# A two-layer hybrid decoder step: output projection started over seven y tiles, swapped token halves in the second up projection, and more products of ones

### What does this kernel compute?

```python
def swiglu(x, w_up, w_down):
    a, u = jnp.split(x @ w_up, 2, axis=-1)             # 1024 -> 2 x 2816
    return (jax.nn.silu(a) * u) @ w_down
def merge(y_a, y_b, ga, gb, p):
    return (jax.nn.sigmoid(ga) * y_a + jax.nn.sigmoid(gb) * y_b) @ p['w_o']
def layer(x, p, mixer):
    x = post_norm(x, 0.5 * swiglu(x, p['ffn1_up'], p['ffn1_down']), ...)    # post_norm: layer norm of DN_ALPHA * x + sub
    parts = split_in(x @ p['w_in'] + p['b_in'])
    y, state = mixer(parts, p)                         # mLSTM and MLA, then merge
    x = post_norm(x, y, ...)
    x = post_norm(x, 0.5 * swiglu(x, p['ffn2_up'], p['ffn2_down']), ...)
    return x, state
```

### What does the change do?

It has these parts, in both layers:

- The first two tiles of the output projection are multiplied over y tiles 0 to 6 before the wait for y tile 7, and over tile 7 behind it.
- In the second up projection (`f_` is 1) the two token halves change roles in the scheme of seven products. The difference that then depends on the first half alone, and three of the four first weight sums, are made inside the norm before it, between the centring of the second half and the wait for its deviation; ScalarE rounds that difference there too. The order of the remaining first differences, sums and lo parts on VectorE and ScalarE is changed, and the first two pairs are taken out of the loop.
- The transposes of the convolution state in the input projection move from before tile 3 to behind tile 5, and the wait for their copy to the second product after them.
- Products of ones (`keep_warm`) are added ahead of seven waits, and four existing bursts of them grow.

```diff
 # TensorE
 def skewed(l, m, tiles):            # input projection and second up projection; hf is the token half
...
+                    keep_warm(hf, 14)
                     for kt in range(KT):
                         pe.wait_ge(xl_made, made + hf * KT + kt + 1)
...
 def pair_groups(i, par, first):
...
-                        pe.wait_ge(x_diff, ff * 8 + {Q2: 4, Q3: 5, Q1: 7, A22: 8}[r])
+                        pe.wait_ge(x_diff, ff * 8 + {Q2: 4 + f, Q3: 5 + f, Q1: 7, A22: 8}[r])
...
-                    t1, t2 = half(0), half(1)
+                    t1, t2 = half(1), half(0)
...
 # end of ffn, f is 1 in the second
                 if f:
-                    keep_warm(0, 12)
+                    keep_warm(0, 36)
                     mean(m, 1)
-                    keep_warm(0, 20)
+                    keep_warm(0, 40)
                     part_sums(m, 1)
                     keep_warm(0, 4)
                     variance(m, 1)
-                    keep_warm(0, 20)
+                    keep_warm(0, 36)
...
 # mlstm, behind the chunk loop
+                keep_warm(6, 26)
                 pe.wait_ge(ch_done, l * NCH + NCH)
...
+                keep_warm(6, 10)
                 pe.wait_ge(n_made, l + 1)
...
                         keep_warm(1, 12, 256)
+                    if b == DEC:
+                        keep_warm(1, 8, 256)
                     if b:
                         pe.wait_ge(c_new, l * DEC + b)
...
 def mla_prompt(l):
+                keep_warm(0, 48)
                 pe.wait_ge(hal_made, l * HA + HA)
...
-                keep_warm(6, 20)
+                keep_warm(6, 40)
                 pe.wait_ge(rms_norm, l * 5 + 5)
...
 # input projection
-                    if tile == 3:
-                        pe.wait_ge(st_loaded, (l + 1) * 48)
-                        pe.sem_inc(waited, 1)
-                        for i in range(2 * HA):
-                            ins = turn(ps[:, 7, i * 24:(i + 1) * 24], conv_in[:, i * P:(i + 1) * P], ident[0:24, 0:24])
-                        ins.then_inc(convst_turned, 1)
-                        pe.wait_ge(convst_read, l + 1)
...
+                pe.wait_ge(st_loaded, (l + 1) * 48)
+                pe.wait_ge(proj_read, l * PROJ + 4 + 4)
+                pe.sem_inc(waited, 1)
+                for i in range(2 * HA):
+                    ins = turn(ps[:, 7, i * 24:(i + 1) * 24], conv_in[:, i * P:(i + 1) * P], ident[0:24, 0:24])
+                ins.then_inc(convst_turned, 1)
                 with pe.Fori(0, 3) as i:
                     for j in range(4):
+                        if j == 1:
+                            pe.wait_ge(convst_read, l + 1)
...
 # output projection
                 pe.wait_ge(g_sig, l * 16 + 16 + 2)
+                for j in range(2):
+                    pe.wait_ge(res_done, l * 24 + 8 + j + 1)
+                    ready(l, B_WO + j)
+                    product(j, B_WO + j, KT - 1, P, YY, True, False, x_all=None if j else l * 8 + 8, made=yl_made)
+                pe.wait_ge(yl_made, l * 8 + 8)
                 pe.wait_ge(g_mul, l * 16 + 16 + 2)
                 pe.sem_inc(waited, 1)
-                for j in range(KT - 2):
+                for j in range(2):
+                    product(j, B_WO + j, 1, P, YY, False, True, k0=KT - 1, off=(KT - 1) * P).then_inc(w_used, 1)
+                for j in range(2, KT - 2):
                     pe.wait_ge(res_done, l * 24 + 8 + j + 1)
                     ready(l, B_WO + j)
-                    product(j % 2, B_WO + j, KT, P, YY, True, True, x_all=l * 8 + 8 if j == 0 else None, made=yl_made).then_inc(w_used, 1)
+                    product(j % 2, B_WO + j, KT, P, YY, True, True).then_inc(w_used, 1)
...
 # ScalarE, norm: deviation of the half hf
                     f(sq_t[:, 0, half(hf)], ps[:, 6 + hf, 0:HT], ACT.Copy).then_inc(squared, 1)
+                    if k == 1 and hf:
+                        act.wait_ge(x_diff, l * 16 + 8 + 1)
+                        f(t_hi[:, 2], t_raw[:, 2], ACT.Copy).then_inc(xd_hi, 1)
                     act.wait_ge(var_acc, m * 4 + hf * 2 + 2)
...
 # VectorE, norm, behind center(1)
+                if k == 1:
+                    dve.wait_ge(normed, m * X_TILES + KT)
+                    step.wait()
+                    diff_t3().then_inc(x_diff, 1)
+                    for r in (Q1, Q3, Q2):
+                        quarter_sum(l, 1, refill, r, 0, 0, 1)
                 dve.wait_ge(std_made, m * 2 + 2)
                 dve.wait_ge(centered, m * X_TILES + 2 * KT)
                 scaled(1, 0, KT)
...
 # VectorE, ffn: first differences, sums and lo parts
+                if f_:
+                    diff_made(2, diff_t1())
+                    diff_made(3, diff_t2())
+                    first_prod(0)
+                    diff_made(4, diff_t4())
+                    half_lo(A11, 0, 0, 0)
+                    diff_lo(2, 1)
+                    half_lo(Q2, 0, 0, 0)
+                    diff_lo(1, 2)
+                    half_lo(Q3, 0, 0, 0)
+                    diff_lo(3, 0)
+                    half_lo(Q1, 0, 0, 0)
+                    quarter_sum(l, f_, k_up, Q4, 0, 0, 1)
+                    first_prod(1)
+                    half_lo(A12, 0, 0, 0)
+                else:
+                    for r in (Q1, Q3, Q2, Q4):
+                        quarter_sum(l, f_, k_up, r, 0, 0, 1)
+                    diff_made(1, diff_t1())
+                    diff_made(2, diff_t2())
+                    half_lo(A11, 0, 0, 0)
+                    diff_made(3, diff_t3())
...
```

More of the change, by code:

```diff
@@ L1506, in silu, with copied @@
                     f(two(tmp[:, j, :]), pair(2 * j), ACT.Silu).then_inc(up_read, 1)
[L1508 to L1520, removed]
+                def copied(b):
+                    f(outs[:, O_M1, :], ps[:, b, 0:HT], ACT.Copy).then_inc(up_read, 1)
+                if f_:
+                    silu(0)
+                    first_hi(A11)
+                    diff_hi(3, 1)
+                    first_hi(Q2)
+                    diff_hi(2, 0)
+                    first_hi(Q3)
+                    first_hi(Q1)
+                    diff_hi(4, 3)
+                    silu(1)
+                    first_hi(A12)
+                    act.wait_ge(w_used, l * B_ALL + k_up + 4 + A11 + 1 + SLOTS)
+                    copied(0)
+                    first_hi(A22)
+                    first_hi(Q4)
+                else:
+                    diff_hi(2, 1)
+                    first_hi(A11)
+                    first_hi(Q2)
+                    silu(0)
+                    diff_hi(3, 2)
+                    first_hi(Q3)
+                    first_hi(Q1)
+                    diff_hi(3, 0)
+                    silu(1)
+                    first_hi(A12)
+                    first_hi(A22)
+                    diff_hi(6, 3)
+                    first_hi(Q4)
                 def group_done(r, i, par):
@@ L1529, in next_hi @@
                         half_hi(r, p + 1, 1 - par, i + par + 1, 4 + p * GROUPS + r + 1)
-                    group_done(A11, i, par)
-                    f(outs[:, O_M1, :], ps[:, b, 0:HT], ACT.Copy).then_inc(up_read, 1)
+                    if not (f_ and isinstance(i, int) and p == 0):
+                        group_done(A11, i, par)
+                        copied(b)
                     for r in (A11, Q2, Q3, Q1):
@@ L1550, in down_hi @@
                     f(w_hi[:, k % SLOTS, :], w_raw[:, k % SLOTS, :], ACT.Copy).then_inc(hi_made, 1)
-                with act.Fori(0, PAIRS // 2 - 1) as i:
+                if f_:
+                    pair_act(0, 0)
+                    pair_act(0, 1)
+                with act.Fori(f_, PAIRS // 2 - 1) as i:
                     for par in range(2):
@@ L1599, in in_projection @@
                     f(two(dst), pair(tile % 4, QK_DIM if tile == 5 else P), ACT.Identity, bias=bias).then_inc(proj_read, 1)
-                    if tile == 2:
-                        act.wait_ge(convst_turned, l + 1)
-                        f(win[:, :, :, 0:3], ps[:, 7, 0:192].rearrange("p (c b j) -> p c b j", c=2 * HA, j=3), ACT.Copy).then_inc(convst_read, 1)
+                act.wait_ge(convst_turned, l + 1)
+                f(win[:, :, :, 0:3], ps[:, 7, 0:192].rearrange("p (c b j) -> p c b j", c=2 * HA, j=3), ACT.Copy).then_inc(convst_read, 1)
                 act.wait_ge(proj_read, l * PROJ + 6 + 4)
@@ L1930, in half, with quarter_sum, diff_t3 @@
                 return slice(hf * HT, (hf + 1) * HT)
+            t1, t2 = half(1), half(0)
+            def quarter_sum(l, f_, k_up, r, p, par, n):
+                a12, a22, q1, q2, q3, q4 = [raw_half(p, par, r_) for r_ in (A12, A22, Q1, Q2, Q3, Q4)]
+                done = l * (8 * PAIRS) + f_ * (4 * PAIRS) + p * 4
+                if r == Q1:
+                    for s in (2 * par, 2 * par + 1):
+                        dve.wait_ge(raw_loaded[s], l * (16 * SLOT_DMAS[s]) + n * 16 + 16 * dmas_through(k_up + s))
+                    v.tensor_tensor(q1, q3, a22, ALU.add).then_inc(q_summed, 1)
+                if r == Q3:
```

(66 more changed lines are left out.)

### What does the profiler show before the change?

One profiled execution on the slowest core, in us unless ns is written; L12 is line 12 of the kernel. 1 busy time (PEld: TensorE's weight loads), 2 busy tenths in 40 slices (PEclk: granted clock), 3 DMA queues, 4 the chain that ended last, 5 costly groups with the idle time before them and its releaser, 6 DMA issues.

```text
span 3198.1 us, 71420 instructions
## 1 busy us (share of the span) xinstructions
PE 3029.2 (95%) x26734; PEld 2841.9 (89%) x26734; DVE 1929.0 (60%) x3312; ACT 1309.2 (41%) x2281; POOL 137.3 (4%) x170
## 2 busy tenths in 40 slices
PE   7999999989999998999999999998999999999997
PEld 7999999767778988999899999996777799999996
DVE  7996354456334458995489944535653344699934
ACT  3554243244344325453345523333434433354514
POOL 0000000000330000000000000000013200000000
PEclk9999999889999999999999999997999999999998
DMA  5333231112562322334223332302135433123331
GB/s 125 96 105 104 75 86 44 40 30 90 194 225 66 92 80 67 100 93 112 77 68 105 102 92 58 106 18 55 29 138 209 154 91 100 53 80 105 103 96 54
DMA packets 443382, 297.27 MB, mean 93 GB/s; under 512 B 24327, under 2 KB 430571, under 8 KB 434985
## 3 DMA queue, kind: packets, MB, share of 16 engines
q1 hardware_dynamic: 430265, 217.05, 24.6%
q0 software_dynamic: 12928, 77.64, 6.5%
HBM read 286.44 MB, written 8.34 MB: 92 GB/s over the span
## 4 chain that ended last, share of the span: by engine, by line
PE 85%; DVE 7%; ACT 4%; issue 3%; DMA 0%; DVEq 0%; ACTq 0%; SPq 0%
PE ps L799 25%; PE ps L697 25%; PE ps L864 8%; PE ps L754 4%; PE ps L1201 3%; PE ps L1216 2%; PE ps L1237 2%; PE ps L951 2%; PE ps L1147 1%; PE ps L725 1%; PE ps L1219 1%; PE ps L1138 1%; PE ps L1125 1%; PE ps L742 1%; ACT prob L1753 1%
## 5 line engine op out<-in xcount | busy, mean ns | idle before, releaser
L1888 DVE TENSOR_TENSOR w_lo<-w_raw,w_hi 128x1024 fp32r<-128x1024 f32 x276 | 335.7, 1223 | 461.8 <-ACT w_hi L1427 456.9
L1427 ACT ACTIVATE w_hi<-w_raw 128x1024 fp32r<-128x1024 f32 x260 | 270.9, 1055 | 631.6 <-PE ps L697 456.7
L799 PE MATMUL ps<-t_hi,w_hi 128*128 128x268 f32 x1280 | 367.7, 287 | 4.1 <-DVE outs L2106 4.1
L799 PE MATMUL ps<-t_hi,w_lo 128*128 128x268 f32 x1280 | 369.3, 288 | 0.0
L799 PE MATMUL ps<-t_lo,w_hi 128*128 128x268 f32 x1280 | 368.4, 288 | 0.0
L799 PE MATMUL ps<-x_hi,w_hi 128*128 128x268 f32 x960 | 276.6, 288 | 12.7 <-DVE h L2041 10.9
L799 PE MATMUL ps<-x_lo,w_hi 128*128 128x268 f32 x960 | 276.5, 288 | 0.0
L799 PE MATMUL ps<-x_hi,w_lo 128*128 128x268 f32 x960 | 276.2, 288 | 0.0
L1495 ACT ACTIVATE w_hi<-q_sums 128x512 fp32r<-128x512 f32 x228 | 143.8, 631 | 263.1 <-DVE q_sums L2033 195.8
L799 PEld LDWEIGHTS ps<-t_hi,w_hi 128*128 128x128 f32 x1280 | 243.7, 190 | 5.0 <-issue 5.0
L799 PEld LDWEIGHTS ps<-t_lo,w_hi 128*128 128x128 f32 x1280 | 243.5, 190 | 0.0
(11 more groups left out here) (455 smaller groups left out, 7306.3 us busy)
## 6 DMA issues: line engine op xcount, KB each, us to landing
w_raw<-in_ffn_up SPq DMA_DIRECT2D x180, 512.0 KB, 4.3
w_raw<-in_w_in SPq DMA_DIRECT2D x72, 512.0 KB, 3.7
w_raw<-in_ffn_down SPq DMA_DIRECT2D x64, 512.0 KB, 3.9
w_raw<-in_ffn_down SPq DMA_DIRECT2D x32, 384.0 KB, 3.3
w_raw<-in_w_o SPq DMA_DIRECT2D x16, 512.0 KB, 3.8
c_smp<-in_state_C SPq DMA_DIRECT2D x16, 256.0 KB, 2.9
out_new_C_sample<-c_smp SPq DMA_DIRECT2D x16, 256.0 KB, 2.3
w_raw<-in_w_pa SPq DMA_DIRECT2D x16, 256.0 KB, 2.7
```

Of the source, the lines that this page charges most:

```text
L799: ins = mm(ps[:, bank, 0:HT], half_slot(w, r)[:, kt * P:(kt + 1) * P], xs[part][:, k0 + kt, cols], start=opened and kt == 0 and n == 0, st ...
L1427: f(w_hi[:, s, :], w_raw[:, s, :], ACT.Copy).then_inc(hi_made, 1)
L1888: v.tensor_tensor(w_lo[:, s, :], w_raw[:, s, :], w_hi[:, s, :].bitcast(F32), ALU.subtract).then_inc(lo_made, 1)
```

### How fast was the old version?

| what | value |
|---|---|
| median of three runs | 3191.63 us (3191.07 to 3196.16) |
| the profiled execution, its own time | 3199.72 us |
| its span in the trace | 3198.1 us |
| mean granted clock of TensorE | 0.972 |
| TensorE busy (PE) | 3029.2 us, 95% |
| VectorE busy (DVE) | 1929.0 us, 60% |
| ScalarE busy (ACT) | 1309.2 us, 41% |
| share of TensorE in the chain that ended last | 85% |

### What did the forecast say?

TensorE, 95% busy, was taken to bound the kernel. Terms of 13, 11, 4.5 and 14 us were summed to 42 us; with something off for overruns the forecast was 3152 us, range 3130 to 3175.

### Did it help?

The edit saved 1.5% of the run time.

The changed kernel takes 3146.57 us (median of four runs, 3140.88 to 3159.95) where the kernel before took 3191.45 us. The measured ratio is 0.9849, 95% interval [0.9833, 0.9865]: 48 us, about 5 us more or less. It is not the quotient of the two medians, which is 0.9859 (45 us). The profiled execution of the changed kernel is the slowest of its four, 3159.95 us, so its trace shows less than the median gained; why is part of what follows.

The account below looks back on a forecast made before the run.

Parts of the forecast that it names:

- Output projection: Output projection, both layers: two projections over seven finished y tiles cover TensorE's 4.0 us wait and slow products behind; 13 us.
- Second up projection: Second up projection's start: VectorE work moved into its 3.41 us wait shortens TensorE's wait, 5.5 us a layer, 11 us.
- Convolution state: Input projection: the 2.2 us wait for the convolution state goes behind other products; 4.5 us together.
- Products of ones: Sample loop and start of latent attention: kept at full clock, they give back perhaps 5 and 2 us a layer; 14 us.
- The norms: Products of ones in the norms: counted as zero gain.
- The other side: Some 230 added products of ones a layer find no wait, cost 56 us; kernel about 3219 us; slower given 0.03.

### Why was the forecast right, and where its terms were off?

The forecast was 3152 us, 3130 to 3175, and the kernel takes 3146.57. The main cause was the one forecast: the reordering removes three waits of TensorE and the half clock behind them. With the reordering alone, all bursts of ones as before, the kernel took 3158.46 us where the kernel before took 3198.64 on the same chip: 39 us by the measured ratio, of 48 for the whole change. Some 34 us of it lie in the three reordered stages of its trace. The added bursts alone gave 17 us (3181.78 us).

- **Output projection, 13 us forecast.** It was to be the wait of 4.0 us a layer and the slow products behind it, covered by two products over the seven finished y tiles. Right: merge and output projection went from 187.96 to 181.48 us and from 187.88 to 181.47, 12.9 us together; putting the old order back into the changed kernel cost 11.8 us in the trace, of which the wait itself was 8.1. Counting the lost products of the whole stretch (77 in 16 us instead of 132), and not the idle time alone, gave the right size. The Trainium skill, "TensorE: Matmul & The Clock Gate", section "HAM oscillation — how this bites in real kernels", describes matmuls that start at the low clock after each wait. The trace agrees here: a wait of 4.03 us, then a granted clock of 0.79 over the stretch, and 1.00 with the wait gone.
- **Second up projection, 11 us forecast.** The forecast moved 3.8 us of VectorE's work into a wait of 3.41 us, and counted 5.5 us a layer because VectorE stays busy through the first pair. Its start gained 6.6 and 5.5 us, of which the rest of the projection gave back 0.5 and 0.2: 11.4 us. The reason was half told: moving the three sums and the difference back cost 3.6 us a layer, which leaves about 3 for the new order, in which the first gated product comes ahead of the lo parts and of the fourth difference, and for the swapped halves.
- **Convolution state, 4.5 us forecast.** This term was too small. Only the idle time of 2.2 us a layer was counted. With the reordering alone the input projection gained 3.8 us in layer 0, because the products behind the wait had run at half the clock (0.44 us for two instead of 0.25). In layer 1 it gained 5.0; there the clock was also down ahead of the transposes before (0.89 from 1968 to 2000 us) and not in that run (1.00). No run put the transposes alone back, so the share of this part is read from its stage. The error is that of leaving out what had been counted for the output projection.
- **Products of ones, 14 us forecast.** The step that failed is "Kept at the full clock, the sample loop and the start of the latent attention give back perhaps 5 and 2 us a layer". The start of the latent attention gave 2.5 us a layer, near the term. Not counted were 1.5 us a layer in the head norm's mean (5.4 to 3.9 us) and 1.8 and 1.7 in the row products ahead of the sample loop. The sample loop did not stay at the full clock: in the profiled execution it took 37.92 and 28.08 us instead of 29.72 and 29.73. The bursts filled the waits, but the clock fell soon behind them, after row products of 16 and 8 columns, though TensorE's longest wait there was 0.16 us in the loops where it fell. In four traces with these bursts the eight loops took 24.3 to 37.9 us, 28.5 in the mean; in three without them the six loops took 25.5 to 29.9, 29.0 in the mean. Taking the three bursts at the loop out cost 11.8 us by the ratios of the timed runs, but in that trace the row products, the head norm's mean and a slower end of the head pairs (the attention's pairs of heads) are 13.6 us longer, so a gain of the loop itself is not shown. The 5 us were the right size of the prize: with 30 more products of ones a layer between the row products and behind them, both loops ran in 24.3 us, for 2.7 us a layer more in the row products.
- **The norms, put at zero.** The norm behind the second feed-forward part took 0.9 us more in layer 0 and the same in layer 1.
- **The other side.** Bursts that find no wait to fill were to cost 56 us, for 3219 us. They found them: TensorE's busy time rose by 18 us, and the added bursts alone made the kernel 17 us faster.

That the sum came so close is in part luck. In the profiled execution the two sample loops lost 6.5 us where 10 were to be gained; against that, the input projection gained 9.9 us where 4.5 were counted, and the row products and the head norm's mean gave 6.5 us that were not counted. The overshoot of 5 us is small beside the 19 us between the changed kernel's own runs, which follow the granted clock: 3140.88 us at 0.994, 3159.95 us at 0.987.

### What carries over to other kernels?

Price a wait of TensorE by the products that its stretch lost, not by its idle time: behind two waits here the clock was at half, and 4.0 us of idle time cost 6.5 us in all, 2.2 us cost 3.8. To cover a wait, look first for real work that is ready (seven of eight tiles of a reduction, here 6.5 us a layer), then for an order on the feeding engine that puts what TensorE needs first; products of ones only fill what is left. And where a total scatters by more than the effect sought, compare the stage in two traces: the 3.6 us a layer that the moved sums were worth were plain there and lost in the median.

### What did the runs show of the hardware that was not expected?

TensorE ran at half its clock in a stretch in which it was never idle. In the changed kernel's sample loop the stretch from 608 to 624 us has 16.00 us of busy time at a granted clock of 0.50, with bursts of twelve products of ones in every round. The Trainium skill, "TensorE: Matmul & The Clock Gate", section "What's actually happening", has the idle engine throttled and activity release it. The waits of this kernel agree with that; this stretch, busy throughout and low for some 30 us, does not.

Whether the clock fell there, and for how long, differed from execution to execution: it fell in six of the eight loops traced with the change's bursts. Two executions, the changed kernel's and one with the early sums and difference moved back out of the norm, reached the row products at 598.58 and 598.06 us, after the same instructions, and ran the loop in 37.92 and 24.27 us. In the second the clock did not fall:

```profile
608.00:624.00 16.00, 16.00 (x129) 13.37 (x126) 14.42 (x21) 3.17 (x5) 0.00 (x0) 1.00 0.59 166
```

With products of ones between and behind the row products both loops of the one trace made kept the full clock, and the granted clock was 0.995 or 0.996 in all four runs. What decides it otherwise is open.
